# Rotary partners by VectorE shuffles in place of TensorE permutation products

**Profiler page.** One profiled execution on the slowest core, in us unless ns is written; L12 is line 12 of the kernel. 1 busy time (PEld: TensorE's weight loads), 2 busy tenths in 40 slices (PEclk: granted clock), 3 DMA queues, 4 the chain that ended last, 5 costly groups with the idle time before them and its releaser, 6 DMA issues.

```text
span 3181.1 us, 45044 instructions
## 1 busy us (share of the span) xinstructions
PE 3112.8 (98%) x18352; PEld 2427.7 (76%) x18352; DVE 1321.3 (42%) x2807; ACT 705.7 (22%) x1252; POOL 285.1 (9%) x240
## 2 busy tenths in 40 slices
PE   8999999999999999999999999999999999999998
PEld 7788899888899878998799988888455445544544
DVE  4622388473488445743357543444211111111111
ACT  3621121262221152102211132420111111111111
POOL 0210010070010100001100013200000000000000
PEclk9999999999999999999999999999999999999999
DMA  6543344433244423443244443235899999999996
GB/s 242 159 146 135 117 173 172 159 106 120 107 169 172 149 106 146 164 168 133 92 181 172 148 158 118 80 136 226 350 428 429 429 429 429 429 429 429 429 429 258
DMA packets 72724, 719.56 MB, mean 226 GB/s; under 512 B 8272, under 2 KB 8272, under 8 KB 10752
## 3 DMA queue, kind: packets, MB, share of 16 engines
q1 hardware_dynamic: 70704, 710.06, 56.5%
q0 software_dynamic: 1872, 7.38, 1.0%
HBM read 716.32 MB, written 1.08 MB: 226 GB/s over the span
## 4 chain that ended last, share of the span: by engine, by line
PE 85%; DMA 9%; DVE 4%; ACT 1%; issue 1%; POOL 0%; SPq 0%; DVEq 0%; POOLq 0%; ACTq 0%
PE bank L287 27%; PE bank L2418 11%; PE bank L1403 10%; PE bank L3596 10%; DMA weight_ring<-in_experts 9%; PE bank L306 9%; PE bank L3627 5%; PE bank L3581 3%; PE bank L3573 2%; PE bank L2716 1%; DVE residual L1148 0%; PE bank L1255 0%; PE bank L1235 0%; PE bank L489 0%; PE bank L1702 0%
## 5 line engine op out<-in xcount | busy, mean ns | idle before, releaser
L287 PE MATMUL bank<-normed_residual,weight_ring 128*128 128x256 f32 x2400 | 533.5, 380 | 0.0
L287 PEld LDWEIGHTS bank<-normed_residual,weight_ring 128*128 128x128 f32 x2400 | 451.7, 190 | 67.4 <-issue 8.7
L3680 DVE TENSOR_TENSOR arena<-bank,arena 128x512 f32<-128x512 f32 x32 | 22.1, 691 | 614.3 <-PE bank L3596 614.3
L287 PE MATMUL bank<-arena,weight_ring 128*128 128x256 f32 x1144 | 253.5, 381 | 4.7 <-ACT arena L1762 3.9
L287 PEld LDWEIGHTS bank<-arena,weight_ring 128*128 128x128 f32 x1144 | 217.5, 191 | 35.2 <-issue 4.8
L3596 PE MATMUL bank<-weight_ring,arena 128*64 128x512 f32 x1024 | 227.7, 593 | 3.1 <-DMA weight_ring<-in_experts 3.1
L3596 PE MATMUL bank<-arena 128*64 128x512 f32 x1024 | 225.2, 592 | 2.3 <-DVE arena L3674 2.3
L306 PE MATMUL bank<-gained_residual,weight_ring 128*128 128x256 f32 x896 | 205.4, 390 | 22.1 <-DVE gained_residual L380 12.0
L3627 PE MATMUL bank<-weight_ring,arena 128*64 128x512 f32 x992 | 219.7, 595 | 0.0
L306 PEld LDWEIGHTS bank<-gained_residual,weight_ring 128*128 128x128 f32 x896 | 175.1, 196 | 49.0 <-DVE gained_residual L380 14.0
L3596 PEld LDWEIGHTS bank<-weight_ring,arena 128*64 128x64 f32 x1024 | 72.6, 137 | 152.8 <-issue 139.0
(11 more groups left out here) (463 smaller groups left out, 4464.6 us busy)
## 6 DMA issues: line engine op xcount, KB each, us to landing
weight_ring<-in_stream SPq DMA_DIRECT2D x290, 1024.0 KB, 4.8
weight_ring<-in_experts SPq DMA_DIRECT2D x126, 2048.0 KB, 18.7
arena<-in_experts SPq DMA_DIRECT2D x66, 2048.0 KB, 18.8
arena<-rows POOLq DMA_DIRECT2D x8, 512.0 KB, 6.7
residual<-in_x SPq DMA_DIRECT2D x2, 512.0 KB, 6.6
arena<-in_mem POOLq DMA_DIRECT2D x1, 1024.0 KB, 5.1
out<-gained_residual SPq DMA_DIRECT2D x4, 256.0 KB, 2.8
constants<-in_con SPq DMA_DIRECT2D x1, 612.5 KB, 11.0
```

The costliest lines, as they stand in the source:

```text
L287: mm = nc.tensor.matmul(PB[b][:, m * T:m * T + T], l, r, start=(kc == 0), stop=(kc == chunks - 1))
L3680: nc.vector.tensor_tensor(CHID, PB[1][:, :], CSILU, ALU.mult).then_inc(sem["hid_ready"], 1)
```

**Timings so far.**

| what | value |
|---|---|
| time, median of 3 runs | 3184.21 us (3181.36 to 3185.9) |
| span of the profiled execution | 3181.1 us |
| busy: TensorE, VectorE, ScalarE, GpSimd | 3112.8 us (98%), 1321.3 us (42%), 705.7 us (22%), 285.1 us (9%) |
| chain that ended last | PE 85%, DMA 9%, DVE 4%, ACT 1%, issue 1% |
| of it, the largest lines | PE L287 27%, PE L2418 11%, PE L1403 10%, PE L3596 10%, DMA of the expert weights 9% |

**Reference program.**

```python
def apply_partial_rope(x, cos, sin):          # second block: half = 8
    half = cos.shape[-1]
    rot = 2 * half
    ...
    x1 = x[..., :half].astype(jnp.float32)
    x2 = x[..., half:rot].astype(jnp.float32)
    r = jnp.concatenate([x1 * c - x2 * s, x1 * s + x2 * c], axis=-1).astype(x.dtype)
    return jnp.concatenate([r, x[..., rot:]], axis=-1)

def apply_rope(x, cos, sin):                  # third block: half = 32
    x1, x2 = jnp.split(x.astype(jnp.float32), 2, axis=-1)
    return jnp.concatenate([x1 * cos - x2 * sin, x2 * cos + x1 * sin], axis=-1).astype(x.dtype)
```

**Change tried.** The partner of each element is fetched by a VectorE shuffle, which permutes partitions within each group of 32, and is multiplied by the sine table in the same temporary. The permutation matrices leave the constants, the sign of the sine goes into the frequency table (negative for the first half), and the third block's rotary features are reordered in the weights so that partners lie 16 apart within 32 partitions. The scores see queries and keys in the same order. The waits that guarded the PSUM banks for the permutations go with them.

```diff
@@ third block @@
-        def rope_pe(pe, r0, pairs, rot, ready):
-            for k, dst in enumerate(pairs):
-                r = r0 + k
-                ready(pe, k)
-                if r >= 2:
-                    pe.wait_ge(sem["rs_ready"], r - 1)
-                n = dst.shape[1] * T
-                nc.tensor.matmul(PB[4 + r % 2][:, 0:n], rot, dst.rearrange("p m t -> p (m t)"), start=True,
-                                 stop=True).then_inc(sem["rot_mm"], 1)
-
-        def rope_dve(dve, r0, pairs, temp):
-            for k, dst in enumerate(pairs):
-                r, m = r0 + k, dst.shape[1]
-                dve.wait_ge(sem["rot_mm"], r + 1)
-                if r >= 2:
-                    dve.wait_ge(sem["rope_done"], r - 1)
-                nc.vector.tensor_tensor(A[:, temp + 2 * (r % 2):temp + 2 * (r % 2) + m, :],
-                                        PB[4 + r % 2][:, 0:m * T].rearrange("p (m t) -> p m t", m=m),
-                                        SIN[:, :].unsqueeze(1).broadcast_to([P, m, T]), ALU.mult).then_inc(sem["rs_ready"], 1)
-
-        def rope_pool(pool, own, r0, pairs, temp):
-            for k, dst in enumerate(pairs):
-                r, m = r0 + k, dst.shape[1]
-                pool.wait_ge(sem["rot_mm"], r + 1)
-                own(nc.gpsimd.tensor_tensor(dst, dst, COS[:, :].unsqueeze(1).broadcast_to([P, m, T]), ALU.mult))
-                own.wait()
-                pool.wait_ge(sem["rs_ready"], r + 1)
-                nc.gpsimd.tensor_tensor(dst, dst, A[:, temp + 2 * (r % 2):temp + 2 * (r % 2) + m, :],
-                                        ALU.add).then_inc(sem["rope_done"], 1)
+        PARTNER2 = [i + 8 if i < 8 else i - 8 if i < 16 else i for i in range(32)]
+        PARTNER3 = [(i + 16) % 32 for i in range(32)]
+
+        def partner_dve(dve, own, r, src, dst, partner):
+
+            if r >= 2:
+                dve.wait_ge(sem["rope_done"], r - 1)
+            own(nc.vector.stream_shuffle(dst, src, partner))
+            own.wait()
+            nc.vector.tensor_tensor(dst, dst, SIN[:, :].unsqueeze(1).broadcast_to([P, src.shape[1], T]),
+                                    ALU.mult).then_inc(sem["rs_ready"], 1)
+
+        def rope_dve(dve, own, k, temp):
+
+            r, src = 12 + k, mla_rope[k]
+            wait_evac(dve, *((("uqr", k) if k < 2 else ("lat", 2))))
+            partner_dve(dve, own, r, src, A[:, temp + 2 * (r % 2):temp + 2 * (r % 2) + src.shape[1], :], PARTNER3)
+
+        def rope_pool(pool, own, k, temp):
+
+            r, dst = 12 + k, mla_rope[k]
+            m = dst.shape[1]
+            pool.wait_ge(sem["rs_ready"], r + 1)
+            own(nc.gpsimd.tensor_tensor(dst, dst, COS[:, :].unsqueeze(1).broadcast_to([P, m, T]), ALU.mult))
+            own.wait()
+            nc.gpsimd.tensor_tensor(dst, dst, A[:, temp + 2 * (r % 2):temp + 2 * (r % 2) + m, :],
+                                    ALU.add).then_inc(sem["rope_done"], 1)
@@ second block @@
-        def rot_pe(pe, r, pair, out):
-
-            nc.tensor.matmul(out[:, :], rot2, pair.rearrange("p m t -> p (m t)"), start=True,
-                             stop=True).then_inc(sem["rot_mm"], 1)
-
-        def rot_dve(dve, r, src):
-
-            dve.wait_ge(sem["rot_mm"], r + 1)
-            if r >= 2:
-                dve.wait_ge(sem["rope_done"], r - 1)
-            nc.vector.tensor_tensor(A[:, RS + 2 * (r % 2):RS + 2 * (r % 2) + 2, :],
-                                    src[:, :].rearrange("p (m t) -> p m t", m=2),
-                                    SIN[:, :].unsqueeze(1).broadcast_to([P, 2, T]), ALU.mult).then_inc(sem["rs_ready"], 1)
+        def rot_dve(dve, own, r, name, p, pair):
+
+            wait_evac(dve, name, p)
+            partner_dve(dve, own, r, pair, A[:, RS + 2 * (r % 2):RS + 2 * (r % 2) + 2, :], PARTNER2)
...
@@ first attention stage, TensorE @@
-            if s == ROT_Q:
-                wait_evac(pe, "ab_bq", 1)
-                rot_pe(pe, 2, even_rot[2][2], PB[6])
...
-            for r in range(2):
-                wait_evac(pe, even_rot[r][0], 0)
-                rot_pe(pe, r, even_rot[r][2], PB[6 + r])
             half_pe(pe, "ab_bv", 0, 1, ht, True)
...
@@ second attention stage, TensorE @@
                 pe.wait_ge(sem["pts_ready"], b0 + h)
-                pe.wait_ge(sem["rs_ready"], R0 + 2 * min(group, 4) + (r > 3 and group < 4))
                 transpose_pe(flat(SM + 2 * ((a0 + h) % 4), 2), PB[6], True).then_inc(sem["pt_mm"], 1)
...
-            if group < 4 and r == 3:
-
-                wait_evac(pe, "mb_q", group)
-                pe.wait_ge(sem["pts_ready"], b0 + 4 * group - 2)
-                rot_pe(pe, R0 + 2 * group, moba_rot[2 * group][2], PB[6])
-            if group < 4 and r == 5:
-                wait_evac(pe, "mb_k", group)
-                pe.wait_ge(sem["o_evac"], b0 + 4 * group - 2)
-                rot_pe(pe, R0 + 2 * group + 1, moba_rot[2 * group + 1][2], PB[7])
...
@@ tables and weights @@
+ROPE3 = list(range(0, 16)) + list(range(32, 48)) + list(range(16, 32)) + list(range(48, 64))
...
+        if d < 16:
+            freq[m, 0] = np.float32(500000.0) ** (-np.float32((d % 8) / 8)) * (-1 if d < 8 else 1)
+        d = ROPE3[m % 64]
+        freq[m, 1] = np.float32(10000.0) ** (-np.float32((d % 32) / 32)) * (-1 if d < 32 else 1)
...
-        "lat": np.concatenate([part(4), part(5), part(6), part(6)], 1),
-        "uqn": uqh[:, :, :128].reshape(384, 1024), "uqr": uqh[:, :, 128:].reshape(384, 512),
+        "lat": np.concatenate([part(4), part(5), part(6)[:, ROPE3], part(6)[:, ROPE3]], 1),
+        "uqn": uqh[:, :, :128].reshape(384, 1024), "uqr": uqh[:, :, 128:][:, :, ROPE3].reshape(384, 512),
```

More of the change, by code:

```diff
@@ L136 @@
 NVEC = _at
-CON = {"ident": 0, "ones": 128, "upto": 256, "from": 384, "rot2": 512, "rot3": 640, "cmask": 768, "iota": 1152, "eps": 1216, "order": 1217}
-NCON = 1225
+CON = {"ident": 0, "ones": 128, "upto": 256, "from": 384, "cmask": 512, "iota": 896, "eps": 960, "order": 961}
+NCON = 969
 NORMS = [("mem", 8), ("ln", 8), ("qn", 3), ("kn", 2)]
@@ L187 @@
 sg_ready ff_ready cv_base cv_ready mean_mm centered ln_out
-ang_ready sincos rot_mm rs_ready rope_done
+ang_ready sincos rs_ready rope_done
 z_mm zabs_ready zln_ready spm_ready rs_mm rs_read sw_ready so_mm so_evac
@@ L231, in program @@
         onward = CT[:, CON["from"]:CON["from"] + P]
-        rot2 = CT[:, CON["rot2"]:CON["rot2"] + P]
-        rot3 = CT[:, CON["rot3"]:CON["rot3"] + P]
         cmask = CT[:, CON["cmask"]:CON["cmask"] + 384]
@@ L2021, in even_slot_pe @@
                 stick_scores_pe(j)
-            six = s in DIFF_T or s in HEADNORM or s in STICK_RS or s == ROT_Q
+            six = s in DIFF_T or s in HEADNORM or s in STICK_RS
             if six:
-                pe.wait_ge(sem["rs_ready"], 3 if s > ROT_Q else 2)
                 if before(DIFF_T, s):
@@ L2044, in even_slot_pe @@
                 stick_tail_pe(pe, STICK_RS.index(s))
-            seven = s in DIFF_PV or s in STICK_SO[1::2] or s == ROT_K
+            seven = s in DIFF_PV or s in STICK_SO[1::2]
             if seven:
-                pe.wait_ge(sem["rs_ready"], 4 if s > ROT_K else 2)
                 if before(DIFF_PV, s):
@@ L2052, in even_slot_pe @@
                     pe.wait_ge(sem["so_evac"], before(STICK_SO, s) // 2 * 2)
-            if s == ROT_K:
-                wait_evac(pe, "ab_bk", 1)
-                rot_pe(pe, 3, even_rot[3][2], PB[7])
             if s in DIFF_PV:
@@ L2154, in even_slot_dve @@
             if s == ROT_Q:
-                rot_dve(dve, 2, PB[6])
+                rot_dve(dve, own, 2, *even_rot[2])
             if s == ROT_K:
-                rot_dve(dve, 3, PB[7])
+                rot_dve(dve, own, 3, *even_rot[3])
             if s in STICK_RS:
@@ L2181, in even_dve @@
             for r in range(2):
-                rot_dve(dve, r, PB[6 + r])
+                rot_dve(dve, own, r, *even_rot[r])
             wait_load(dve, "p1")
@@ L2236, in moba_slot_pe @@
                             mm.then_inc(sem["sc_mm"], 1)
-            group, r = s // 6 + 1, s % 6
             h = moba_head(s - 2)
@@ L2248, in moba_slot_pe @@
                 pe.wait_ge(sem["o_evac"], b)
-                pe.wait_ge(sem["rs_ready"], R0 + 2 * min(group, 4))
                 if h % 4 == 1:
@@ L2272, in moba_pe @@
             half_pe(pe, "mb_v", 0, 0, ht, True, h_after("b2_1_in"))
-            for r in range(2):
-                wait_evac(pe, moba_rot[r][0], 0)
-                rot_pe(pe, R0 + r, moba_rot[r][2], PB[6 + r])
             half_pe(pe, "mb_v", 0, 1, ht, True)
@@ L2316, in moba_dve @@
             for r in range(2):
-                rot_dve(dve, R0 + r, PB[6 + r])
+                rot_dve(dve, own, R0 + r, *moba_rot[r])
             for s in range(26):
@@ L2325, in moba_dve @@
                 if s < 18 and s % 6 == 3:
-                    rot_dve(dve, R0 + 2 * (s // 6 + 1), PB[6])
+                    rot_dve(dve, own, R0 + 2 * (s // 6 + 1), *moba_rot[2 * (s // 6 + 1)])
```

(12 more changed lines are left out.)

**Estimate beforehand.** TensorE was taken as the limit, busy 98% of the span and 85% of the last-ending chain. Products 12.5 us plus bank waits 2.5 less new waits 2 gave 13 us off 3184.2, so 3171 us, range 3164 to 3180.

**Outcome.** The edit saved 0.67% of the run time.

| kernel | time, median us | range | runs |
|---|---|---|---|
| before | 3183.43 | 3181.36 to 3185.90 | 4 |
| changed | 3161.18 | 3160.72 to 3163.01 | 4 |

The ratio is 0.9933 with a 95% interval of 0.9921 to 0.9945: 22 us faster (17.5 to 25), where 13 were forecast and the range went to 20 (3164 from the 3184.2 us of the forecast). The two profiled executions differ by 3181.1 - 3161.2 = 19.9 us; that of the changed kernel was the slowest of its four, 3163.01 us.

What follows compares the result with a forecast made beforehand.

Steps and rivals of the forecast that it cites:

- The products' time: Three attention stages: fifteen matmuls leave TensorE, fourteen of 512 columns and one of 256, 14.5 x 0.86 = 12.5 us saved.
- The path to the end: Late expert weight stream, 9% of the chain: moves forward by what TensorE saves earlier, so the saving reaches the end.
- Three waits for a bank: Permutations on TensorE: three waits for ScalarE to free their bank, 2.5 us in all, expected to go.
- 2 us of new ones: Other waits expected to appear in place of the bank waits, about 2 us, subtracted from the saving.
- The third block, seen only as a risk: Its level chain: called tighter, two-SBUF-operand products took 1.49 us beside GpSimd and TensorE already waited; no term in the sum.
- VectorE has room: VectorE, 42% busy: fifteen shuffles at about a product's cost, 15 x 0.7 = 10.5 us, fit beside TensorE.
- The strongest case against: Shuffle and product 1.5 us each beside GpSimd, all on TensorE's path: 45 us against 15 saved, about 3214 us; no separate chance.
- The head of the first stage: First attention stage: no trip through TensorE, so GpSimd's last addition, ending at 1099.70 with scores not before 1102.57, ends earlier.

**Why the prediction was right in its direction and wrong in its size.**

The change made the kernel 22 us faster (3183.4 to 3161.2 us); 13 us were forecast, with 20 as the most in the range. The main cause is that the change took two things away: the permutations' time on TensorE, which the forecast priced rightly, and the round trip through TensorE, for which other engines, and then TensorE itself, had waited. In the traces the three stretches with rotations became 19.7 us shorter: 12.5 us are the fifteen products' own time, and 7.3 us the round trip, 3.2 in the second attention stage and 4.1 in the third block. The forecast had 0.5 us in place of these 7.3. With fifteen idle products of the same size put into the changed kernel, for which nobody waited, the same stretches lost only 10.7 us: nearly half of the 19.7 us does not come back with the work.

- **The products' time, forecast 12.5 us: right.** A product was 0.86 us by the gap between its start and the next projection's, and an idle product in the same place cost 0.87. In the third block the sum does not split so cleanly: three idle products, 2.15 us of work, cost only 0.3 us there, in good part because TensorE did them while it would have waited for GpSimd.
- **The path to the end: right.** What TensorE saved came through undiminished. The matmuls of the changed kernel run 19.0 us ahead behind its last rotation and still do at 2300 and 3000 us, deep in the expert stage, though that stage moves 428 GB/s: the stream of expert weights starts earlier by as much.
- **Three waits for a bank, forecast 2.5 us, less 2 us of new ones: the failing step, first half.** At three places of the second attention stage a permutation wanted the PSUM bank that transposes had just written, and TensorE waited until ScalarE had read it. These waits cost 1.07 us each with the break around them, 3.2 us, and no new wait took their place: TensorE is busy for 130.00 of 130 us in that stage. With those three waits alone put back, no product with them, the stage took 3.02 us longer. The 2 us of new waits were a guess with no row behind it.
- **The third block, seen only as a risk: the failing step, second half.** In that block's chain of level products each matmul of TensorE waits for one operand from VectorE and one from GpSimd. The forecast read these waits, feared that more work on VectorE would make them longer, and entered nothing for them in its sum. It did not ask what those two engines had been waiting for. The trace of the kernel before shows it: VectorE stood idle 11.9 us and GpSimd 10.1 us until the three permutations came. GpSimd's two operations for the second rotation and its two for the next level product then ran back to back and ended at 1957.25 us, and that product, for which TensorE had stood idle for 2.47 us, began at 1957.35. The shuffles need no turn of TensorE, so GpSimd's chain begins earlier: the wait fell to 1.27 us, the one of 1.32 us for VectorE went, and so did a stretch of 3.79 us at a granted clock of 0.59 right behind the long wait, which had cost 1.5 us. With the third block alone back on TensorE it lost 5.5 us in that block, where its three products are 2.2. The long wait came back there, and the clock fell behind it again; in the five traces without that wait it did not fall there.
- **VectorE has room, forecast 15 x 0.7 = 10.5 us: right.** A shuffle of 128x512 took 0.73 us, one of 128x256 0.43, the engine is busy 11.1 us more, and in the three stages no wait of TensorE for it grew. The Trainium skill, "VectorE: DVE Perf Modes", section "Rules for kernel authors", has all permutations at the same cost, about 2400 ns for a tile of 32 partitions by 2048; a quarter of that is an estimate of 0.6 us for 512 columns, somewhat under the 0.73 of the trace. The strongest case against, 3.0 us for shuffle and product and all of it on the path, did not come about: the pair took 1.4 to 2.0 us, beside TensorE. Eleven of the fifteen products by the sine kept the 0.69 us that they took before (the forecast's 0.72 is half of two with the gap between them); four ran beside GpSimd and took longer, at most 1.27 us.
- **The head of the first stage: right.** GpSimd's last addition ended 1.9 us earlier, the scores never waited for it, and that stage gained its four products, 3.4 us, and nothing else.

What stays open: the two traces differ by 19.9 us, the medians by 22.2 with an interval of 17.5 to 25. The changed kernel's trace is of its slowest execution. A second one of it is 2.4 us shorter, and all of that lies ahead of the first rotation, so executions of one kernel differ by as much as is missing. Every kernel with something put back also took 2 to 5 us more by its median than its altered stretches lost (the idle products 12.4 against 10.7, the second stage 14.5 against 10.1). In the traces such losses lie where no rotation is: 2.7 us at the entry to the experts with the third block back on TensorE, 4.0 us in the last normalisation with the second stage back. The granted clock falls for short stretches at such places, in some executions and not in others. These kernels ran on another chip than the second runs of the changed one; the kernel before was no slower on theirs (3182.9 us against 3183.8), but the changed kernel was not run there. Whether the change also makes such losses rarer, and so gains the last 2 us, was not settled.

**What to carry to other kernels.**

Before an operation is taken off the busiest engine, look up who waits for its result, not only what it costs: idle rows of other engines that end with it are a chain that will start earlier, and if the busiest engine later waits for that chain, the wait goes too. A wait of the busiest engine for a helper is not yet a sign that the helper is overloaded; follow the helper's own rows back to what it waited for. A product that borrows a shared PSUM bank costs its own time and, where the bank is still full, also the eviction it has to wait for (here at three of the second stage's eight products), so price the two together.

**What the runs showed of the hardware.**

Beside GpSimd, VectorE's product of two SBUF operands took 1.27 us (1094.03 to 1095.30) where it takes 0.69 alone, and the GpSimd operation next to it 1.72 in place of 1.27. The shuffle, which reads one operand, was hardly slowed: 0.75 us with GpSimd at work throughout (1091.86 to 1092.61), where it takes 0.72 to 0.73 alone, and 0.43 for 256 columns with GpSimd at work throughout. The Trainium skill, "SBUF — State Buffer", section "SBUF: two separate sides", says that VectorE with two SBUF inputs and GpSimd hold a shared pair of ports in turn, each for its whole instruction. The trace agrees nearly: GpSimd's addition ended at 1094.75, and the product that had started at 1094.03 ended 0.55 us later, 0.14 us sooner than a whole product would have. So a product fed from PSUM (0.68 to 0.69 us in the kernel before, beside GpSimd too) turned into one that can collide; here it had the room.
